# Eight attention gate tiles by seven half products a pair inside the state-space stage, with the z rows kept in DRAM

## The diff under test

The eight gate tiles of the attention branch come first in the stream, as four pairs; their 28 half products fill slots 0 to 13 of the state-space stage, two in each. The eight projections all stand behind the stage. The sums of the activations in `t_h2` share memory with the z rows, so the z rows go to DRAM as they are made and come back during the stage; three of the eight states are loaded later too, since the weight sums lie where they go.

```diff
+                def z_out(w):
+                    m = 2 * (w - Z_FIRST)
+                    if w == Z_FIRST + 1:
+                        act.wait_ge(s_zout, 32)
+                    act.wait_ge(s_took3, 5 * w + 5)
+                    act.wait_ge(s_first3, 2 * w + 2)
+                    for i, row in enumerate(z_at[w - Z_FIRST]):
+                        act.dma_start(z_dram[m + i], row).then_inc(s_zout, 16)
...
-                for i in range(6):
-                    dve.tensor_copy(zT[:, 2 + i, :], z_at[i]).then_inc(s_zc, 1)
...
-                act.wait_ge(s_zc, 6)
+                act.wait_ge(s_zout, 16 * 8)
...
-                sp.dma_start(states, ins["state"].rearrange("n (b d) -> n b d", b=NB)).then_inc(s_st6, 16)
+                from_state = ins["state"].rearrange("n (b d) -> n b d", b=NB)
+                sp.dma_start(states[:, 0:KEPT, :], from_state[:, 0:KEPT, :]).then_inc(s_st6, 16)
                 load_tiles(sp, T_MERGE + RING, T_MERGE + 2 * RING)
+                sp.wait_ge(w_used, T_MERGE + 8)
+                sp.wait_ge(s_gd, 5 * 4)
+                sp.dma_start(states[:, KEPT:NB, :], from_state[:, KEPT:NB, :]).then_inc(s_st6, 16)
+                sp.wait_ge(s_st6, 32)
+                sp.dma_start(zT, z_dram.rearrange("m p n -> p m n")).then_inc(s_st6, 16)
...
-                def early_out(k):
-                    act.wait_ge(s_early, k + 1)
-                    act.activation(early[:, k // 2, (k % 2) * HALF:(k % 2 + 1) * HALF],
-                                   psum[:, (2, 7)[k % 2], 0:HALF], ACT.Copy).then_inc(s_earlyout, 1)
-
-                early_out(0)
+                def gate_copies(s):
+                    for i in in_slot(s):
+                        p, k = i // 7, i % 7
+                        if k == 0:
+                            act.wait_ge(s_gp, 6 * p + 1)
+                            if p:
+                                act.wait_ge(s_gd, 5 * p)
+                            act.activation(gpart[0], gate_bank(i), ACT.Copy).then_inc(s_ga, 1)
+                        if k == 2:
+                            act.wait_ge(s_gp, 6 * p + 3)
+                            act.activation(early[:, 2 * p, 0:HALF], gate_bank(i), ACT.Copy).then_inc(s_ga, 1)
+
+                gate_copies(0)
...
                     act.wait_ge(s_csb, k + 1)
+                    if g:
+                        gate_copies(k + 1)
...
-                def early_half(k):
-
-                    n, act_of = T_MERGE + k // 2, (A.at(a_q, 8, NT), hT)[k // 2 % 2]
-                    tile_ready(pe, n)
-                    if k >= 2:
-                        pe.wait_ge(s_earlyout, k - 1)
-                    for c in range(DC):
-                        mm = pe.matmul(psum[:, (2, 7)[k % 2], 0:HALF], lhsT=w_of(n, c),
-                                       rhs=act_of[:, c, (k % 2) * HALF:(k % 2 + 1) * HALF],
-                                       start=(c == 0), stop=(c == DC - 1))
-                    mm.then_inc(s_early, 1)
-                    if k % 2:
-                        pe.wait_ge(s_early, k + 1)
-                        pe.sem_inc(w_used, 1)
-
-                early_half(0)
+                def gate_slot(s):
+
+                    for i in in_slot(s):
+                        p, k = i // 7, i % 7
+                        n = T_MERGE + 2 * p
+                        a11, a12, _, a22 = tile_halves(n)
+                        if k in (0, 5):
+                            tile_ready(pe, n + (k == 5))
+                        if k in (1, 3, 4, 6):
+                            pe.wait_ge(s_gsum, 4 * p + {1: 2, 3: 3, 4: 3, 6: 4}[k])
+                        if k == 0 and p:
+                            pe.wait_ge(s_gd, 5 * p - 1)
+                        if k == 1 and p:
+                            pe.wait_ge(s_gd, 5 * p)
+                        if k in (2, 4):
+                            pe.wait_ge(s_ga, 2 * p + k // 2)
+                        if k in (3, 5, 6):
+                            pe.wait_ge(s_gd, 5 * p + {3: 1, 5: 2, 6: 3}[k])
+                        wv, x = ((a11, block_of(hT, 0, 0)), (gsum[:, 1], t_h2[1]), (a12, block_of(hT, 1, 0)),
+                                 (gsum[:, 2], t_h2[2]), (gsum[:, 0], t_h2[0]), (a22, t_h2[3]),
+                                 (gsum[:, 3], block_of(hT, 1, 1)))[k]
+                        mm = half_product(pe, gate_bank(i), wv, x, added=k in (2, 6), more=k in (0, 4))
+                        if k < 6:
+                            mm.then_inc(s_gp, 1)
+                        else:
+                            mm.then_inc(w_used, 2)
+
+                gate_slot(0)
...
-                    if g and k + 1 < NCU:
-                        early_half(k + 1)
+                    if g:
+                        gate_slot(k + 1)
...
+                def gate_sums(p, lo, hi):
+                    for k in range(lo, hi):
+                        weight_sum(dve, T_MERGE + 2 * p, gsum, k, sum_link)
+
+                def gate_reads(s):
+                    for i in in_slot(s):
+                        p, k = i // 7, i % 7
+                        at, (u0, u1) = gate_bank(i), gpart
+                        if k == 6:
+                            dve.wait_ge(w_used, T_MERGE + 2 * p + 2)
+                            took(dve.tensor_tensor(early[:, 2 * p, HALF:NT], u0, at, ALU.add))
+                            if p < 3:
+                                gate_sums(p + 1, 0, 4)
+                        elif k % 2 or k == 4:
+                            dve.wait_ge(s_gp, 6 * p + k + 1)
+                            if k == 1:
+                                dve.wait_ge(s_ga, 2 * p + 1)
+                                took(dve.tensor_tensor(u0, u0, at, ALU.add))
+                            elif k == 3:
+                                took(dve.tensor_tensor(u1, u0, at, ALU.add))
+                            elif k == 4:
+                                took(dve.tensor_tensor(early[:, 2 * p + 1, HALF:NT], u1, at, ALU.add))
+                            else:
+                                took(dve.tensor_tensor(early[:, 2 * p + 1, 0:HALF], u1, at, ALU.add))
+
+                gate_sums(0, 0, 2)
...
+                gate_reads(0)
+                gate_sums(0, 2, 4)
...
+                    if k % G_SSD:
+                        gate_reads(k + 1)
                     if k >= 1:
                         post(k - 1)
                     if k < NCU:
                         mid(k)
+                        if k % G_SSD == 0:
+                            gate_reads(k + 1)
...
-                for e in range(LATE):
-                    u = T_MERGE + 2 * (EARLY + e)
-                    if e == 3:
+                for m in range(8):
+                    n = T_MERGE + 8 + m
+                    tile_ready(pe, n)
+                    if m in (6, 7):
                         pe.wait_ge(s_std8, G_SSD)
-                    before = e if e < 3 else e - 1
-                    for k, (out, act_of) in enumerate(zip(pairs_of(e), (A.at(a_q, 8, NT), hT))):
-                        tile_ready(pe, u + k)
-                        if e:
-                            pe.wait_ge(s_sig if k else s_pd, before)
-                        project(pe, u + k, out, act_of).then_inc(w_used, 1)
-                    if e < 2:
+                    elif m >= 2:
+                        pe.wait_ge(s_pd, m - 1)
+                    project(pe, n, pair[LATE_PAIR[m]], A.at(a_q, 8, NT)).then_inc(w_used, 1)
+                    e = m // 2
...
+                for m in range(8):
+                    dve.wait_ge(w_used, T_MERGE + 8 + m + 1)
                     dve.wait_ge(s_eg, m + 1)
-                    dve.tensor_tensor(early[:, 2 * m, :], early[:, 2 * m, :], early[:, 2 * m + 1, :],
-                                      ALU.mult).then_inc(s_ep, 1)
-                for e in range(LATE):
-                    dve.wait_ge(s_sig, e + 1)
-                    if e:
-                        dve.wait_ge(s_mg, e)
-                    dve.tensor_tensor(halves(tm8), halves(sg8[:, e % 2, :]), pairs_of(e)[0],
+                    if m:
+                        dve.wait_ge(s_mg, m)
+                    dve.tensor_tensor(halves(tm8), halves(early[:, m, :]), pair[LATE_PAIR[m]],
                                       ALU.mult).then_inc(s_pd, 1)
-                    dve.wait_ge(s_pd, e + 1)
-                    m = (EARLY + e) % 8
-                    if e == 0:
+                    dve.wait_ge(s_pd, m + 1)
+                    if m == 0:
                         dve.wait_ge(s_shin, 16)
                     dve.tensor_tensor(merged[:, m, :], merged[:, m, :], tm8, ALU.add).then_inc(s_mg, 1)
...
+                    if m == 5:
+                        act_sums(dve, t_h, hT, act_link, 0, 3)
+                act_sums(dve, t_h, hT, act_link, 3, 4)
```

More of the change, by code:

```diff
@@ L293, in build @@
         short_dram = nc.dram_tensor("short_dram", [8, P, NT], F32).ap()
+        z_dram = nc.dram_tensor("z_dram", [8, P, NT], F32).ap()
         def slid(q0, nq, k0, nk, h0=0, nh=H_ATT):
```

(140 more changed lines are left out.)

1 line of the change is left out of this document (added).

## What the kernel has to compute

```python
def parallel_mixer(h, lw, attend, ssm_conv_prev, ssm_h0, sc_conv_prev):
    (z, xbc, dt_raw, q, k, v, qi, ki, wi, gb, gc, hv, gate_logits) = jnp.split(h @ lw['w_in'], split_at, axis=-1)
    y_a, ssm_conv_new, ssm_h = ssd_mixer(z, xbc, dt_raw, ...)      # chunked scan, 4 chunks of 128 tokens
    y_b = attend(q, k, v, qi, ki, wi)
    u, sc_conv_new = causal_dwconv(gc * hv, sc_conv_prev, lw['sc_conv_w'])
    y_c = gb * u
    g_a, g_b, g_c = jnp.split(jax.nn.sigmoid(gate_logits), 3, axis=-1)
    merged = g_a * (y_a @ lw['w_out_ssm']) + g_b * (y_b @ lw['w_out_att']) + g_c * (y_c @ lw['w_out_sc'])
    return merged @ lw['w_o'], (k, v, ki, ssm_h, ssm_conv_new, sc_conv_new)
# in ssd_mixer, behind the scan:
    gy = (y.reshape(b, l, SSD_INNER) * jax.nn.silu(z)).reshape(b, l, SSD_GROUPS, -1)
    gy = gy * lax.rsqrt(jnp.mean(gy * gy, axis=-1, keepdims=True) + EPS)
```

## Where the time went without the edit

| | us |
|---|---|
| median of 3 runs (lowest to highest) | 1421.88 (1419.09 to 1425.63) |
| the profiled execution's own time, and its span | 1419.23, 1417.6 |
| busy in the span: TensorE, VectorE, ScalarE, GpSimd | 1291.8 (91%), 738.5 (52%), 262.2 (18%), 282.5 (20%) |
| stretch 741 to 846 of the span, inside the state-space stage: TensorE, VectorE busy | 93.7, 62.2 of 105 |
| stretch 879 to 946, behind it: TensorE, VectorE busy | 66.9, 52.4 of 67 |

### Its profile

How to read it: one execution, slowest core, us unless ns; L and a number is a source line. 1 busy time by engine, 2 the same in 40 slices (tenths; PEclk the granted TensorE clock), 3 DMA queues, 4 the chain that set the end, 5 groups by cost and what they waited for, 6 DMA issues and landing times. The chain is left out here.

```text
span 1417.6 us, 19388 instructions
## 1 busy us (share of the span) xinstructions
PE 1291.8 (91%) x6905; PEld 925.0 (65%) x6905; DVE 738.5 (52%) x1429; ACT 262.2 (18%) x562; POOL 282.5 (20%) x399
## 2 busy tenths in 40 slices
PE   5999999999999999999989988999999799777763
PEld 2787667788778777767777766888878533222222
DVE  1534588898877777010125568775666522111125
ACT  2201211222223333010122122400002300000001
POOL 0214334333433434131200002000002301111001
PEclk7899999999999999999999998999999899999995
DMA  9453243333331333655541113312244699999944
GB/s 365 161 115 87 71 151 119 120 95 114 119 119 60 119 120 131 214 184 182 187 172 45 31 31 122 136 60 89 90 180 180 247 419 419 419 420 419 420 164 186
DMA packets 65282, 250.88 MB, mean 177 GB/s; under 512 B 9802, under 2 KB 19434, under 8 KB 51978
## 3 DMA queue, kind: packets, MB, share of 16 engines
q1 hardware_dynamic: 48546, 213.34, 39.9%
q0 software_dynamic: 10112, 20.47, 4.3%
q10 hardware_dynamic: 6536, 15.90, 3.9%
HBM read 234.47 MB, written 22.91 MB: 182 GB/s over the span
## 5 line engine op out<-in xcount | busy, mean ns | idle before, releaser
L362 PE MATMUL psum<-arena 128*128 128x272 f32 x2408 | 568.5, 394 | 4.8 <-DVE arena L2291 2.0
L362 PEld LDWEIGHTS psum<-arena 128*128 128x128 f32 x2408 | 453.2, 190 | 116.0 <-issue 17.5
L384 POOL TENSOR_TENSOR arena<-arena 128x512 f32<-128x512 f32 x96 | 127.6, 1329 | 202.8 <-DMA arena<-in_weights 156.6
L2800 PE MATMUL psum<-arena 128*64 128x512 f32 x512 | 117.8, 605 | 24.3 <-DMA arena<-in_w_gu 21.9
L1467 PE MATMUL psum<-arena 128*128 128x272 f32 x512 | 123.0, 398 | 0.0
L1467 PEld LDWEIGHTS psum<-arena 128*128 128x128 f32 x512 | 96.3, 191 | 25.8 <-DVE arena L1593 3.6
L2800 PEld LDWEIGHTS psum<-arena 128*64 128x64 f32 x512 | 35.4, 137 | 96.0 <-issue 72.1
L2822 PE MATMUL psum<-arena 128*64 128x512 f32 x256 | 65.3, 655 | 16.7 <-issue 14.4
L2874 DVE TENSOR_TENSOR arena<-arena,psum 128x256 f32<-128x256 f32 x16 | 6.8, 422 | 132.9 <-ACT arena L2865 132.9
L1593 DVE TENSOR_TENSOR arena<-arena,psum 128x272 f32<-128x272 f32 x16 | 7.0, 439 | 131.0 <-ACT arena L1544 131.0
L1787 PE MATMUL psum<-arena 128*128 128x272 f32 x256 | 64.0, 404 | 3.0 <-PEq L206 3.0
(11 more groups left out here) (382 smaller groups left out, 1504.5 us busy)
## 6 DMA issues: line engine op xcount, KB each, us to landing
arena<-in_weights SPq DMA_DIRECT2D x153, 512.0 KB, 4.5
arena<-in_w_gu SPq DMA_DIRECT2D x32, 2048.0 KB, 33.7
arena<-in_w_down SPq DMA_DIRECT2D x16, 2048.0 KB, 35.3
arena<-in_weights ACTq DMA_DIRECT2D x16, 512.0 KB, 4.3
arena<-in_pages_k POOLq DMA_DIRECT2D x40, 128.0 KB, 3.7
arena<-in_x SPq DMA_DIRECT2D x2, 2176.0 KB, 13.1
arena<-in_pages_v SPq DMA_DIRECT2D x32, 128.0 KB, 3.3
arena<-in_pages_v POOLq DMA_DIRECT2D x32, 128.0 KB, 3.4
```

Of the source, the lines that this page charges most:

```text
L362: mm = pe.matmul(out, lhsT=w[:, c * P:c * P + P], rhs=x[:, c, :], start=(c == 0 and not added), stop=(c == 3), skip_group_check=added or more)
L384: link(dve.tensor_tensor(sums[:, k], a, b, op))
L2800: mm = pe.matmul(psum[CAP * e:CAP * e + CAP, 2 + k, :].rearrange("p (o f) -> p o f", o=2), lhsT=xgT[:, k, lo:lo + CAP], rhs=wv[:, e, c4], ...
```

## On the chip

New time over old: 1.0075, so slower.

| | before | changed |
|---|---|---|
| median, us (lowest to highest) | 1422.29 (1419.09 to 1425.63) | 1434.99 (1433.02 to 1436.31) |
| ratio to before, 95% interval | | 1.0075 (1.0054 to 1.0096) |
| profiled execution, us; its span | 1419.23; 1417.6 | 1433.02; 1431.4 |
| state-space stage, from TensorE's first matmul in it to its first product with the loaded states | 719.95 to 857.56: 137.61 | 720.85 to 871.19: 150.34 |
| in that stretch busy: TensorE, VectorE, GpSimd | 123.7, 74.5, 4.0 | 123.0, 94.1, 4.9 |

The change costs 12.7 us, and the state-space stage alone grew by 150.34 - 137.61 = 12.7 us. TensorE comes to the stage 0.9 us later than before and leaves it 13.6 us later, and the span is 13.8 us longer; so what has to be explained lies in this stage. Its length is read from one trace of each kernel.

A forecast was written before the change was run, and what follows sets the result against it. TensorE was taken to set the state-space stage's pace in gated units, narrowly ahead of VectorE. From 1421.9 us, less 1.3 for empty slots, plus 3.7 for sums and 0.3 at the start: 1424.6; predicted 1424, range 1416 to 1432.

The forecast's parts named there:

- two reads of 0.44 us a slot fit into VectorE's idle 1.35 us: State-space loop: VectorE's new reads fit between one unit's arguments and the previous unit's outputs, adding no time.
- the sums of the weights are the main cost: End of three pairs: four VectorE sums (2.8 us) make outputs late, costing 1.2 us each place, 3.7 us.
- The start of the stage, put at 0.3 us: Start of the state-space stage: two weight sums, mostly hidden behind slot 0, cost 0.3 us.
- an empty slot gives back little: Slots 14 and 15: of 7.7 us TensorE time removed, each emptied slot returns about 0.6 us, 1.3 us total.
- VectorE would be late in every gated unit: State-space stage: VectorE some 0.7 us late in 13 gated units, giving 1434 us; slower by over 0.5% had chance 0.17.
- the rest counts as nothing: The z rows by DRAM and the late projections add nothing, since neither is waited for.

## Afterwards

### Why the prediction was wrong

The main cause: in the first unit of each chunk VectorE reads a slot's half products behind its mix, and two of the next slots hold a half product that waits for such a read. At both places TensorE waited about 2.6 us, and the slot then took 5.4 to 5.6 us in place of 3.84, at a granted clock of 0.70 to 0.71; the stretches around them grew by 4.2 us each, 8.4 of the 12.7 us by which the stage and the kernel grew. With nothing changed but the place of these reads, ahead of the mix, the kernel took 1425.0 us against 1425.3 of the kernel before (ratio on record 1.0006, where the change as made had 1.0075), and its stage was 8.3 us shorter than that of the change as made.

- That two reads of 0.44 us a slot fit into VectorE's idle 1.35 us, between the arguments of one unit and the outputs of the one before, and so cost nothing: this step failed. It weighed the reads as work, and as work two of them do fit. It did not ask who waits for them, and TensorE's wait for a read stood in the sum at nothing; it measured 2.66 and 2.55 us, with 1.6 and 1.75 us more for the slower slots. In nine of the thirteen units that have reads they stand in that gap; in the other four, each the first of its chunk, they stand behind the mix, which needs the exponentials. In the second chunk of the changed kernel's trace these reads began at 770.69 us, 3.8 after TensorE had finished the half products that they read (about 766.9), though VectorE had stood idle for 1.32 us between. The kernel before had no such reader: ScalarE copied each half tile out of its bank, and two banks in turn gave it a unit's time.
- The Trainium skill says (PSUM — Partial Sum Buffer, section "Engine vs sequencer instructions") that the queues of ScalarE, VectorE and GpSimd are "strict FIFO". The trace agrees: the ready read stood behind an operation that waited 1.32 us, and began only once the mix was done.
- That the sums of the weights are the main cost, 1.2 us at each of three places, was somewhat too large and of the wrong rank. The stretches with them grew by 1.5, 1.0 and -0.2 us, 2.3 in all for 3.7. With the reads ahead of the mix, taking the sums off VectorE made these stretches 0.88, 0.85 and 0.79 us shorter. With the sums made by GpSimd, and the reads left where they were, the kernel still took 1434.1 us (ratio 1.0069).
- The start of the stage, put at 0.3 us, cost 2.2: VectorE's first arguments came behind the read of slot 0, which waited for ScalarE's copy, and behind two sums (1.42 us). This is read from the trace; no run took it alone. Another of the kernels, whose code is the same up to there, took 21.1 us for it, against 22.1 here and 19.9 before, so the figure moves by some 1 us of itself.
- That an empty slot gives back little was right: by the trace the stretch with the two grew shorter by 0.1 us, for the 1.3 forecast. With 16 matmuls that nothing reads put back into them the stage took 150.20 us against 150.34. With the slots empty the granted clock was lower, 0.67 against 1.00: four y products took 0.70 us behind the empty slots and 0.45 behind the filled ones.
- That VectorE would be late in every gated unit, the stronger way to a slower end, did not happen: its 1434 us lie near the measured 1435 by luck, since they come from a mechanism that the trace does not show. Of the thirteen gated slots behind the first, two waited for a read and one for a copy by ScalarE (0.95 us); of the nine y products with a gated slot just ahead of them, two waited for VectorE (1.21 and 1.26 us).
- That the rest counts as nothing held as far as the traces go: with the change the stage began 0.9 us later than before, in the other kernels between 1.3 us earlier and 2.2 later, and from its end to the end of the span it took 560.2 us against 560.0. In the four kernels of the experiments, which differ from the changed one only inside the stage, this last part took 563.6 to 564.1 us; so it moved by 3.4 to 3.9 us between the two sessions without a change. None of these parts was tried alone.

What remains open is the rest of the stage. With the reads moved it was still 142.1 us against 137.6, though the kernel took as long as the one before; with the sums on GpSimd too it was 139.3. By the trace 2.7 of the 4.5 us that the moved reads leave stand ahead of the first y products and 3.1 in the three stretches that hold the sums; the other stretches together were 1.3 us shorter. No trace of the kernel before was kept from the session of this run, so whether its stage took 137.6 us there too is not known, and how much of each stretch is the clock was not tried apart.

### What to carry to other kernels

A read of PSUM added to a busy loop has two prices: its own length, and the place in its engine's order, which decides when the producer may go on. So for each added operation look up who waits for it, and put it ahead of a place where its own engine waits for another one; here moving the call that makes the reads was worth 0.7%, more than all the rest of the change cost. And work taken from an engine that waits in every round for a chain through others gives back only what the chain leaves: by the trace, eight matmuls put back into each of two empty slots, 7.7 us of TensorE's time, cost nothing here.

### What the runs showed of the hardware

Behind waits of 2.66 and 2.55 us TensorE lost more than the wait: the next eight matmuls took 5.43 and 5.59 us, at a granted clock of 0.71 and 0.70, so partly at the lower of its levels, 1.2 GHz in place of 2.4. In both places TensorE had also stood idle 2.3 us some 10 us earlier. With the reads moved that first wait of 2.3 us was still there, the second one was gone or 0.30 us, and the same slots took 3.91 us. Some slots were slow after a single wait too: in the kernel before a slot behind a single wait of 2.32 us took 4.83 us, and with the reads moved another behind one of 2.38 us, with one of 0.72 some 13 us earlier, took 5.41 (clock 0.70), while behind waits of 2.33 and 2.32 us two others took 3.84 and 3.83. What decides between these the runs do not show.

While GpSimd made four weight sums (5.34 us), short VectorE operations beside them stretched: 0.28 us in the changed kernel became 1.20, and 0.20 became 1.15, with the same forms. Not all did: beside the next four sums (746.90 to 752.72) a product of two operands in SBUF became 1.76 us, from 0.69, and the operation behind it, which has an operand in PSUM, stayed at 0.68. GpSimd's timeline first, then VectorE's, of the kernel with the sums on GpSimd:

```profile
718.72 5.34 POOL L387 TENSOR_TENSOR arena<-arena 128x512 f32<-128x512 f32 x4 [15.15 <-POOLq L206]
...
746.90 5.82 POOL L387 TENSOR_TENSOR arena<-arena 128x512 f32<-128x512 f32 x4 [19.94 <-PE psum L364]
```

```profile
718.94 1.20 DVE L1984 SCALAR_TENSOR_TENSOR arena<-arena 128x80 f32<-128x80 f32 x1
720.28 1.15 DVE L1986 TENSOR_SCALAR arena<-arena 128x80 f32<-128x80 f32 x1
...
747.06 1.76 DVE L2031 TENSOR_TENSOR arena<-arena 128x512 f32<-128x512 f32 x1
748.74 0.68 DVE L2016 TENSOR_TENSOR arena<-psum,arena 128x512 f32<-128x512 f32 x1
```

The Trainium skill (Perfetto Trace Analysis, section "Optimizing Scalar/DVE Operations") says that the two share a read port of SBUF, so that moving operations between them might not help; these rows agree with it.
